# A retention layer on eight cores: another table of slots for the heads' rotations, transposes and normed outputs

**Profile.** One profiled execution on the slowest core, in us unless ns is written; L12 is line 12 of the kernel. 1 busy time (PEld: TensorE's weight loads), 2 busy tenths in 40 slices (PEclk: granted clock), 3 DMA queues, 4 the chain that ended last, 5 costly groups with the idle time before them and its releaser, 6 DMA issues.

```text
span 792.9 us, 13653 instructions; the slowest of 8 cores (788.1 to 792.9 us)
## 1 busy us (share of the span) xinstructions
PE 622.6 (79%) x4272; PEld 359.6 (45%) x4272; DVE 402.8 (51%) x919; ACT 417.1 (53%) x790; POOL 105.7 (13%) x301
## 2 busy tenths in 40 slices
PE   0217757878878887879988898978888779799994
PEld 0204445645545544545444454645545445344442
DVE  0043445665675763312366665675656643223676
ACT  3066972475283663554577746373755724553432
POOL 4000011221112112000011121213122130000000
PEclk9999888999999999999999999999999998999998
DMA  8997392039984008350189996003000072600594
GB/s 180 167 266 200 74 152 42 1 57 189 171 126 73 1 2 133 90 123 1 55 179 212 190 129 87 2 1 107 1 1 1 1 126 56 140 1 1 195 303 165
DMA packets 31313, 79.36 MB, mean 100 GB/s; under 512 B 3846, under 2 KB 14598, under 8 KB 31116
## 3 DMA queue, kind: packets, MB, share of 16 engines
q1 hardware_dynamic: 15996, 49.62, 24.3%
q0 software_dynamic: 15248, 28.88, 24.1%
HBM read 77.99 MB, written 25.17 MB: 130 GB/s over the span
## 4 chain that ended last, share of the span: by engine, by line
PE 51%; ACT 16%; DVE 12%; issue 10%; DMA 7%; another core or an unknown queue 2%; POOL 1%; DVEq 1%; ACTq 0%; SPq 0%; POOLq 0%
ACT R L880 14%; PE ps L640 13%; PE ps L710 11%; PE ps L524 7%; DVE R L1072 5%; DVE R L1080 4%; DMA R<-w_ada 4%; PE ps L624 3%; PE ps L647 3%; DMA R<-R 2%; PE ps L579 2%; PE ps L667 2%; ACT L880 2%; DVE R L1077 1%
## 5 line engine op out<-in xcount | busy, mean ns | idle before, releaser
L880 ACT ACTIVATE R<-ps 128x384 bf16<-128x384 f32 (+6 forms) x366 | 216.8, 623 | 316.3 <-PE ps L640 113.4
L640 PE MATMUL ps<-R 128*128 128x384 bf16 x1024 | 193.0, 339 | 26.3 <-DMA R<-w_in 16.6
L640 PEld LDWEIGHTS ps<-R 128*128 128x128 bf16 x1024 | 99.3, 101 | 88.6 <-issue 37.7
L1072 DVE TENSOR_TENSOR R<-R 128x1024 bf16<-128x1024 bf16 (+4 forms) x212 | 112.2, 567 | 49.8 <-ACT R L880 41.3
L710 PE MATMUL ps<-R 128*128 128x512 bf16 x512 | 113.3, 379 | 0.0
L1080 DVE SCALAR_TENSOR_TENSOR R<-R,ps 128x128 f32<-128x128 f32 x240 | 83.2, 347 | 58.2 <-DVE R L1080 27.3
L488 POOL CAST R<-R 128x128 bf16<-128x128 f32 x240 | 70.3, 293 | 267.1 <-DVE R L1080 267.0
L880 ACT ACTIVATE R<-R 128x512 bf16<-128x512 bf16 (+7 forms) x164 | 96.4, 624 | 13.1 <-DMA R<-x 9.2
L1072 DVE TENSOR_TENSOR R<-ps,R 128x512 bf16<-128x512 f32 (+2 forms) x82 | 50.7, 635 | 78.7 <-PE ps L553 65.1
L710 PEld LDWEIGHTS ps<-R 128*128 128x128 bf16 x512 | 49.3, 98 | 57.4 <-issue 0.9
L624 PE MATMUL ps<-R 128*128 128x512 bf16 x256 | 63.8, 394 | 0.0
(11 more groups left out here) (70 smaller groups left out, 507.3 us busy)
## 6 DMA issues: line engine op xcount, KB each, us to landing
R<-x SPq DMA_DIRECT2D x48, 512.0 KB, 6.7
out<-R POOLq DMA_DIRECT2D x16, 512.0 KB, 8.6
out<-R SPq DMA_DIRECT2D x16, 512.0 KB, 4.4
R<-w_in POOLq DMA_DIRECT2D x6, 1024.0 KB, 18.3
R<-w_ada POOLq DMA_DIRECT2D x8, 512.0 KB, 24.0
R<-w_out POOLq DMA_DIRECT2D x2, 2048.0 KB, 17.3
R<-R SPq DMA_DIRECT2D x64, 64.0 KB
R<-ctx SPq DMA_DIRECT2D x4, 512.0 KB, 7.2
```

Source lines behind the costliest of these rows:

```text
L640: ins = e.matmul(ps[t % 2][:, 0:384], M.hT[:, ic, t * 128:(t + 1) * 128], W(ic, 1024 + h * 512, 1408 + h * 512), start=ic == 0, stop=ic == 7)
L880: return e.activation(out=out, in_=in_, func=func, **kw)
L1072: return e.tensor_tensor(out=out, in0=in0, in1=in1, op=op)
```

**Old kernel.**

| | us |
|---|---|
| median of three runs (792.04 to 796.35) | 792.49 |
| profiled execution, device time | 794.46 |
| its span on core 7, first to last instruction | 792.9 |
| PE busy in the span | 622.6 |
| DVE busy | 402.8 |
| ACT busy | 417.1 |
| POOL busy | 105.7 |

**Computes.**

```
h = modulate(rms_norm(x, g_pre), shift, scale)                 # (16, 2048, 1024)
f_in, f_gate, q, k, v, r_gate = split(h @ w_in)                # 4 retention heads of 128
q, k = axial_rotary(q) * QK_SCALE, axial_rotary(k)
# per chunk of 128 positions, forward (and the same backward):
scores = (qc @ kc.T) * decay_mat
out    = scores @ vc + (qc * q_decay) @ state
state  = chunk_decay * state + (kc * k_decay).T @ vc
ret    = group_norm(out_f + out_b) * gn_gain * silu(r_gate)     # mean and variance per head
y      = concat([fourier_branch(f_in, f_gate), ret]) @ w_out
out    = x + gate * rms_norm(y, g_post)
```

**Modification.** Only the two tables differ. Of `EARLY`, which holds for seven heads, (0,1) to (1,3): R1 moves from slot 10, where it stood behind T and QD0, to slot 9, behind BN0 and ahead of T; X1 from 12 to 11; R2 within slot 13 ahead of QD1; R3 from 17 to 16, ahead of QD2; X3 from 19 to 17; KV(0,2) from 16 to 17 and its ST from 17 to 18; ST(0,1) from 14 to 15, behind OT2. Of `LATE`, which holds for eight heads: each N one slot earlier, N3 in slot 11 to N0 in slot 14. OTp and OT keep their slots. No operation is added or removed. From slot 8 on, the order of banks 2 and 3 is now X0, KV(0,0), X1, OTp3, KV(0,1), OTp2, OTp1, X2, OTp0, SC0, X3, KV(0,2), SC1.

```
-EARLY = {6: [("R", 0)], 8: [("X", 0)], 10: [("QD", 0), ("R", 1), ("KV", 0, 0)], 11: [("ST", 0, 0)], 12: [("X", 1)],
-         13: [("QD", 1), ("R", 2), ("KV", 0, 1)], 14: [("ST", 0, 1)], 15: [("X", 2)],
-         16: [("QD", 2), ("KV", 0, 2), ("SC", 0)], 17: [("R", 3), ("PT", 0), ("ST", 0, 2)], 18: [("SC", 1)],
-         19: [("X", 3), ("PT", 1)]}
+EARLY = {6: [("R", 0)], 8: [("X", 0)], 9: [("R", 1)], 10: [("QD", 0), ("KV", 0, 0)], 11: [("X", 1), ("ST", 0, 0)],
+         13: [("R", 2), ("QD", 1), ("KV", 0, 1)], 15: [("X", 2), ("ST", 0, 1)], 16: [("R", 3), ("QD", 2), ("SC", 0)],
+         17: [("X", 3), ("PT", 0), ("KV", 0, 2)], 18: [("SC", 1), ("ST", 0, 2)], 19: [("PT", 1)]}
 LATE = {0: [("QD", 3), ("KV", 1, 3), ("SC", 2)], 1: [("ST", 1, 3), ("KV", 0, 3), ("PT", 2)],
         2: [("KV", 1, 2), ("ST", 0, 3)], 3: [("ST", 1, 2), ("SC", 3)],
-        4: [("KV", 1, 1), ("PT", 3), ("O", 3)], 5: [("ST", 1, 1), ("BN", 3), ("KV", 1, 0), ("O", 2)], 6: [("ST", 1, 0), ("BN", 2)],
-        7: [("O", 1)], 8: [("BN", 1), ("O", 0)], 9: [("BN", 0)], 10: [("T",)], 12: [("N", 3)],
-        13: [("N", 2), ("OTp", 3)], 14: [("N", 1), ("OT", 3), ("OTp", 2)], 15: [("N", 0), ("OT", 2), ("OTp", 1)],
+        4: [("KV", 1, 1), ("PT", 3), ("O", 3)], 5: [("ST", 1, 1), ("BN", 3), ("KV", 1, 0), ("O", 2)],
+        6: [("ST", 1, 0), ("BN", 2)], 7: [("O", 1)], 8: [("BN", 1), ("O", 0)], 9: [("BN", 0)], 10: [("T",)], 11: [("N", 3)],
+        12: [("N", 2)], 13: [("N", 1), ("OTp", 3)], 14: [("N", 0), ("OT", 3), ("OTp", 2)], 15: [("OT", 2), ("OTp", 1)],
         16: [("OT", 1), ("OTp", 0)], 17: [("OT", 0)]}
```

**Outcome.** The edit saved 3.4% of the run time.

The changed kernel takes 766.79 us (median of four runs, 765.32 to 767.99); the kernel before, run beside it, 792.49. The ratio of the means is 0.966, with a 95% interval of 0.962 to 0.970. Forecast were 765.3 us against 792.49, a ratio of 0.9657.

The account below looks back on a forecast made before the run. No single engine bounds the kernel; it goes from wait to wait. Heads 19.2 us, KV(1,3) 8.1 and Fourier stages 0.9, less 1.0 beside casts, make 27.2 us: 767.3 profiled, 765.3 us against the median 792.49; range 757 to 784.

Parts of the forecast that it names:

- The front: Head's slots 9 to 15: X1's 2.59 us wait for R1 goes, but only 1.0 us a head is kept.
- the walk: Head (1,3) followed through the new order on PE, ACT and DVE, with times from the trace before.
- The back and KV(1,3): Head's slots 16 to 19: next head starts 2.7 us earlier; KV(1,3)'s seven waits in slot 0, 8.1 us, go entirely.
- The root: ACT's square root for T in each head: table load and root come 0.6 us later, as R1 precedes T.
- The price beside the casts: R2 beside POOL's last cast: loss of 0.14 us in seven heads, 1.0 us; bounds 0 to 2.7 us.
- the walk of (0,2): Same stepwise reckoning for head (0,2): 2.4 us won, besides the wait at KV(1,3).
- The rival of the clock: PE's clock stays low through the gate's projections, slots 16 to 19: 3 us a head slower, 813 us; chance 0.05.
- The Fourier stages: Stages (0,4) and (1,4): OTp3's 0.46 us wait for N3 goes, 0.9 us in two batches; KV(1,3)'s wait there also goes.
- The bank chain: Rival: late DVE makes OTp1, X3 and SC1 wait, giving back the back stretch's gain: 777 us, 772 to 786; chance 0.14.
- Batch 0 won what batch 1 did: Against the rival that batch 0's gain is lost to transfers tied to a fixed time: 776 us; chance 0.06.
- the three forecast waits: PE's new waits in a head's front: OTp3 1.3 us, KV(0,1) 1.0 us, OTp1 1.6 us.

Follow-up runs that it names:

- the front alone: Kernel before with only R1, X1, R2, ST(0,1) and each N moved as in the change; R3, X3, KV(0,2) and its ST stay: 787.15 us, ratio 0.991.

**Why the prediction was right, and where it missed.**

**The front.** Right in place and size: R1 and X1 free PE, and DVE's order takes most of it back at OTp3, KV(0,1) and OTp1 (1.3, 1.0 and 1.6 us forecast; 1.02, 1.07 and 1.24 on core 0, 1.52 at OTp1 in heads at full clock). The 0.9 us a head of the front alone is the walk's 1.0. That ST(0,1) behind OT2 sets OTp1 was shown by moving it.

**The back and KV(1,3).** 2.7 us and 0.95 to 1.40 us a head: in (1,1) and (1,3) the measured 4.2 us is their sum, with the front in it. Head (1,2) is 0.6 us short of it, and there six of eight cores had a clock of 0.96; the two at 1.00 lasted 42.26 us, 4.1 less than before. Putting KV(0,2) back cost 2.8 us a head: the term hangs on the order of the ring, as the walk had it.

**The root** came 0.59 us later, forecast 0.6; N3 started 5.5 us behind BN0, as walked (610.4 less 604.89).

**The price beside the casts.** Forecast 0.14 us a head; R2 with QD1 took 2.85 us where 2.76 is usual, so 0.09, 0.6 us in seven heads instead of 1.0. POOL's last cast lay beside it, on core 0:

```profile
591.89 0.29 POOL L488 CAST R<-R 128x128 bf16<-128x128 f32 x1 [0.23 <-DVE R L1079]
592.41 0.62 POOL L488 CAST R<-R 128x128 bf16<-128x128 f32 x1 [0.23 <-DVE R L1079]
```

The cast pays more, 0.62 for 0.29 us; in the seven heads of all eight cores 51 of 56 casts in this place took 0.62 us or more. By the rule of the Trainium skill (SBUF — State Buffer, Who interferes with whom) the later of the two waits for the whole of the earlier. That agrees with the direction here, for the cast came second and was delayed. No run here shows the port by itself.

**Head (0,2): missed by 2.6 us.** The step that failed is the walk of (0,2), 2.4 us and 0.95 at KV(1,3): it has PE go on as soon as X1's wait is away. On core 2 it does, and the head lasts 50.1 us, the walked 3.4 less than 53.5 on the same core before. Core 5 is the same. On the six other cores PE stands inside a projection with nothing to wait for in the profile, which the row puts down as `issue`. Core 0, slots 5 to 7:

```profile
201.32 0.81 PE L640 MATMUL ps<-R 128*128 128x384 bf16 x4
204.60 0.99 PE L640 MATMUL ps<-R 128*128 128x384 bf16 x4 [2.47 <-issue]
...
206.98 3.54 PE L640 MATMUL ps<-R 128*128 128x384 bf16 x16
```

Five other cores have such a stop in slot 12, of 1.5 to 5.3 us, and three of these one more at KV(0,2), of 0.6 to 1.7 us. When the changed kernel ran again, six cores stopped too, and two lasted 50.13 us. Before, two cores had one in slot 5 (0.55 and 1.35 us) and none in slot 12, where X1's wait of 2.58 us stood right behind the projection. On core 0 the stop and the slower matmuls behind it (3.54 for 2.76) make the head 54.32 us. The rival of the clock is in this too, but as the smaller part. What PE waits for there is taken up in the last section.

**The Fourier stages: missed by 1.7 and 2.2 us in the other direction.** Walked were two waits, 0.46 and 0.96 us, 1.4 in each stage; both went. In all, PE's waits of over 0.15 us in the stage (medians of the cores) fell by 1.7 us, from 11.25 to 9.59 in (0,4) and from 11.03 to 9.33 in (1,4). The other 1.5 and 1.9 us are the speed of the matmuls, behind a wait that the walk did not look at. PE in (1,4) before, the second matmul of F6 and the projection behind it:

```profile
654.34 0.58 PE L630 MATMUL ps<-R 128*128 128x512 bf16 x1 [4.18 <-ACT R L880]
654.72 3.62 PE L624 MATMUL ps<-R 128*128 128x512 bf16 x8
```

The same two after, core 0, and OTp3, which waits no more:

```profile
629.85 0.38 PE L630 MATMUL ps<-R 128*128 128x512 bf16 x1 [2.83 <-ACT R L879]
630.06 1.89 PE L624 MATMUL ps<-R 128*128 128x512 bf16 x8
...
646.47 0.39 PE L696 MATMUL ps<-R 128*128 128x128 bf16 x4
```

ACT is held there by a shuffle (its own wait is for a DMA, 5.54 us before and 4.18 after). Behind 4.18 us PE's projection ran at half speed, behind 2.83 at full: 1.7 us of difference, the lower clock level (the granted clock was 0.50 in the one and 1.00 in the other). In (0,4) of the same execution the wait was 4.00 us, the projection 3.62, the stage's clock 0.93 and its length 49.74 us. The length of the wait alone does not decide it: before, core 4 waited 3.80 us there, and the projection ran at full speed, 1.89 us. Over the cores that projection was slowed (over 2 us from its first matmul to the next instruction, 1.73 usual) in 15 of 16 stages before, 9 of 16 after, and 12 of 16 when the changed kernel ran again; the stages then lasted 48.93 and 48.89 us. PE's waits added up to 9.60 and 9.50 us there, so they had fallen by 1.7 and 1.5 us again, and 1.2 and 0.4 us of those gains were clock. So 0.4 to 1.9 us of a Fourier stage's gain is clock that differs from execution to execution, and the forecast's sum owes its closeness partly to it.

**The rivals.** The bank chain does bind, at OTp1, but for 1.5 us and not for 3 or more. Batch 0 won what batch 1 did, except in (0,2). The clock fell in single heads, as in (1,3) on core 0 and in (1,2) on six cores, for 1.2 us at most (core 4) and not for 3. That is more than the 0.15 us that the prediction read from head (1,1): with fewer waits in the head, less of the lower clock is taken up by them.

**What to carry to other kernels.**

Where engines follow an order written by hand and hand over through a short ring of buffers, walk one period of the new order through all engines, with each buffer's last reader, from the rows of the old trace: here that gave the place of the three forecast waits and their length to 0.3 us. Put what frees a buffer (ST, OT) ahead of what has time, and put a consumer late in the ring if its data are late, for everything behind it in the ring waits too (2.8 us a head for one part). A wait that is removed may have covered another, such as a stop of the instruction stream; the gain is then less in those stages. And a sum that comes out is not yet a walk that does: here stages missed by up to 2.6 us, in opposite directions.

**What the runs showed of the hardware.**

```profile
q1 hardware_dynamic: 12, 0.79, 168.4%
q8 instruction: 1, 0.02, 3.5%
```

One packet of the instruction queue lies within the stop, beside the weights; in the 6 us ahead of it there was none. It landed at 203.58 us, and PE went on at 204.60. Head (0,2) has nine stops of over 0.4 us on the eight cores of this execution, and each of them ends 0.6 to 1.4 us after a packet of that queue, 16,384 bytes each time, has landed: that fits PE waiting there for its instructions, though no row names a releaser. In the kernel before, the packet of the same place landed inside X1's wait on cores 0 and 1, and ahead of it on the others. The Trainium skill (Runtime: NRT & Kernel Launch, Instruction fetch mechanics) has the sequencer fetch its instructions in blocks of 16 KiB by a DMA queue of its own, with a cost that is mostly hidden. The packet's size agrees; hidden it was not, with 2.47 us on core 0 and up to 5.29 us on core 1. That the weights delayed the packet was not tried; head (1,0), in which the DMA engines are busy for 0.88 to 0.93 of the time and not for 0.93 to 0.98 as in (0,2), has no stop on any core.

The lower clock level is paid out of waits as far as there are any behind it. After the change projections 14 and 15 lost 1.52 us in head (1,3) on core 0; 0.5 us of that came off OTp2's and OTp1's waits, and the head was 1.0 us longer. In the kernel before, with more waits, head (1,1) had the same mean clock of 0.96 and was only 0.15 us longer than (1,3) on the same core.
